# A chunked recurrent scan on one core, with the work of neighbouring chunks interleaved

### What does this kernel compute?

```python
def wkv_scan(r, decay, k, v, kk, b, s0, reverse):
...
    def step(s, inp):
        r_t, w_t, k_t, v_t, kk_t, b_t = inp
        sa = jnp.einsum('bhvk,bhk->bhv', s, -kk_t)
        s = s * w_t[:, :, None, :] + sa[..., None] * b_t[:, :, None, :] + v_t[..., None] * k_t[:, :, None, :]
        return s, jnp.einsum('bhvk,bhk->bhv', s, r_t)

    s, ys = lax.scan(step, s0, xs, reverse=reverse)
...
def wkv_bidir(prep, s0s):
...
    yf, sf = wkv_scan(r, df, kf, v, kk, bf, s0s[0], False)
    yb, sb = wkv_scan(r, db, kb, v, kk, bb, s0s[1], True)
    return yf + yb, sf, sb
```

### Which lines change?

Scores, turned rows, the first inverse and the first level's first product of chunk n+1 are issued within the levels of chunk n; outputs and state update of chunk n come after that first product. Arrays that both chunks now hold (the turned V and Q, the masked Q.K, the transposed inverse) get a second buffer in tables that are no longer read. The scores share accumulation bank 3 with the R products and the outputs; the solve goes to bank 2. GpSimd's program is unchanged.

```diff
@@ -1305,84 +1305,129 @@
 
 
 def rwkv_scan_pe(s, m):
+
     pe, sem = s.eng, s.sem
     n_lv = len(LEVELS)
     pe.wait_ge(sem["scan_start"], s.next("scan_start"))
     pe.wait_ge(sem["diff_out"], s.next("diff_out"))
-    for n in range(STEPS):
-        at = [slice(chunk_at(d, n) * C, chunk_at(d, n) * C + C) for d in range(2)]
-
-        def chunk(d, x, hp):
-            return (m.arr_v if x == "V" else m.arr[d][x])[:, hp, at[d]]
-
+
+    def chunk(n, d, x, hp):
+        c = chunk_at(d, n)
+        return (m.arr_v if x == "V" else m.arr[d][x])[:, hp, c * C:c * C + C]
+
+    def scores(n):
         for d in range(2):
+            if n:
+                pe.wait_ge(sem["mats"], s.next("mats"))
             for hp in range(HP):
-                for bank, w, lhs, rhs in ((1, 1, "B", "K"), (0, 0, "Q", "K")):
-                    ins = quad(pe, m.place(d, bank, w, hp), chunk(d, lhs, hp), chunk(d, rhs, hp))
+                for w, lhs in ((1, "B"), (0, "Q")):
+                    ins = quad(pe, m.place(d, 3, w, hp), chunk(n, d, lhs, hp), chunk(n, d, "K", hp))
             ins.then_inc(sem["scored"], s.one("scored"))
+
+    def turns(n):
         for d in range(2):
             for hp in range(HP):
                 for w, src in enumerate("VQ"):
-                    ins = turn_quad(pe, m, m.place(d, 2, w, hp), chunk(d, src, hp))
+                    ins = turn_quad(pe, m, m.place(d, 2, w, hp), chunk(n, d, src, hp))
             ins.then_inc(sem["rows_turned"], s.one("rows_turned"))
-        for lv, b in enumerate(LEVELS):
-            for d in range(2):
-                pe.wait_ge(sem["lt_out"], s.next("lt_out"))
-                pe.wait_ge(sem["joined" if lv else "masked"], s.next("joined" if lv else "masked"))
-                for hp in range(HP):
-                    ins = quad(pe, m.place(d, 0, 0, hp), m.lt(d, n_lv * n + lv)[:, hp, :], m.inv(d)[:, hp, :])
-                ins.then_inc(sem["u_done"], s.one("u_done"))
-            if lv == 0:
-                if n:
-                    pe.wait_ge(sem["y_out"], s.next("y_out", 2))
-                for d in range(2):
-                    for hp in range(HP):
-                        for w, lhs in enumerate("BQ"):
-                            ins = quad(pe, m.place(d, 3, w, hp), chunk(d, lhs, hp), chunk(d, "R", hp))
-                    ins.then_inc(sem["scored_r"], s.one("scored_r"))
-            if lv == 1:
-                for d in range(2):
-                    pe.wait_ge(sem["tok_out"], s.next("tok_out"))
-                    for hp in range(HP):
-                        ins = turn_quad(pe, m, m.place(d, 2, 0, hp), chunk(d, "B", hp))
-                    ins.then_inc(sem["b_rows"], s.one("b_rows"))
-            if lv == n_lv - 1:
-                for d in range(2):
-                    pe.wait_ge(sem["state"], s.next("state"))
-                    for hp in range(HP):
-                        quad(pe, m.place(d, 2, 0, hp), chunk(d, "K", hp), m.state(d)[:, hp, :],
-                             start=True, stop=False)
-                        ins = quad(pe, m.place(d, 2, 0, hp), m.mats_qk(d)[:, hp, :], m.tok_v(d)[:, hp, :],
-                                   start=False, stop=True)
-                    ins.then_inc(sem["z_done"], s.one("z_done"))
-            for d in range(2):
-                pe.wait_ge(sem["u_out"], s.next("u_out"))
-                for hp in range(HP):
-                    ins = quad(pe, packed(m.new_place(d, hp), b), m.u(d)[:, hp, :],
-                               picked(m.inv_t(d)[:, hp, :], b, 1 - d))
-                ins.then_inc(sem["n_done"], s.one("n_done"))
-            if lv == 2:
-                pe.wait_ge(sem["b_rows_out"], s.next("b_rows_out", 2))
-                ada_rows_pe(s, m, 0, 4 + n)
-            if lv == 3:
-                ada_turn_pe(s, m, 0, 4 + n)
+
+    def lower(n, lv):
+        for d in range(2):
+            pe.wait_ge(sem["lt_out"], s.next("lt_out"))
+            pe.wait_ge(sem["joined" if lv else "masked"], s.next("joined" if lv else "masked"))
+            for hp in range(HP):
+                ins = quad(pe, m.place(d, 0, 0, hp), m.lt(d, n_lv * n + lv)[:, hp, :], m.inv(d)[:, hp, :])
+            ins.then_inc(sem["u_done"], s.one("u_done"))
+
+    def join(n, b):
+        for d in range(2):
+            pe.wait_ge(sem["u_out"], s.next("u_out"))
+            for hp in range(HP):
+                ins = quad(pe, packed(m.new_place(d, hp), b), m.u(d)[:, hp, :],
+                           picked(m.inv_t(d, n)[:, hp, :], b, 1 - d))
+            ins.then_inc(sem["n_done"], s.one("n_done"))
+
+    def b_rows(n):
+        for d in range(2):
+            if n == 0:
+                pe.wait_ge(sem["tok_out"], s.next("tok_out"))
+            for hp in range(HP):
+                ins = turn_quad(pe, m, m.place(d, 2, 0, hp), chunk(n, d, "B", hp))
+            ins.then_inc(sem["b_rows"], s.one("b_rows"))
+
+    def scores_r(n, d):
+        if n:
+            pe.wait_ge(sem["y_out"], s.next("y_out"))
+        else:
+            pe.wait_ge(sem["masked"], d + 1)
+        for hp in range(HP):
+            for w, lhs in enumerate("BQ"):
+                ins = quad(pe, m.place(d, 3, w, hp), chunk(n, d, lhs, hp), chunk(n, d, "R", hp))
+        ins.then_inc(sem["scored_r"], s.one("scored_r"))
+
+    def keyed(n):
+        for d in range(2):
+            pe.wait_ge(sem["state"], s.next("state"))
+            if n + 1 < STEPS:
+                pe.wait_ge(sem["tok_out"], s.next("tok_out"))
+            for hp in range(HP):
+                quad(pe, m.place(d, 2, 0, hp), chunk(n, d, "K", hp), m.state(d)[:, hp, :], start=True, stop=False)
+                ins = quad(pe, m.place(d, 2, 0, hp), m.mats_qk(d, n)[:, hp, :], m.tok_v(d, n)[:, hp, :],
+                           start=False, stop=True)
+            ins.then_inc(sem["z_done"], s.one("z_done"))
+
+    def solve(n):
         for d in range(2):
             pe.wait_ge(sem["joined"], s.next("joined"))
             pe.wait_ge(sem["z_out"], s.next("z_out"))
             for hp in range(HP):
-                ins = quad(pe, m.place(d, 0, 0, hp), m.inv_t(d)[:, hp, :], m.z(d)[:, hp, :])
+                ins = quad(pe, m.place(d, 2, 1, hp), m.inv_t(d, n)[:, hp, :], m.z(d)[:, hp, :])
             ins.then_inc(sem["sa_done"], s.one("sa_done"))
-        pe.wait_ge(sem["mods_copied"], 5 + n)
+
+    def outputs(n):
         for d in range(2):
             pe.wait_ge(sem["sa_out"], s.next("sa_out"))
             for hp in range(HP):
                 y, new = m.place(d, 3, 0, hp), m.place(d, 3, 1, hp)
-                quad(pe, y, m.state(d)[:, hp, :], chunk(d, "R", hp), start=True, stop=False)
-                quad(pe, y, m.tok_v(d)[:, hp, :], m.mats_qr(d)[:, hp, :], start=False, stop=False)
+                quad(pe, y, m.state(d)[:, hp, :], chunk(n, d, "R", hp), start=True, stop=False)
+                quad(pe, y, m.tok_v(d, n)[:, hp, :], m.mats_qr(d)[:, hp, :], start=False, stop=False)
                 quad(pe, y, m.sa(d)[:, hp, :], m.mats_br(d)[:, hp, :], start=False, stop=True)
-                quad(pe, new, m.tok_q(d)[:, hp, :], m.tok_v(d)[:, hp, :], start=True, stop=False)
+                quad(pe, new, m.tok_q(d, n)[:, hp, :], m.tok_v(d, n)[:, hp, :], start=True, stop=False)
                 ins = quad(pe, new, m.tok_b(d)[:, hp, :], m.sa(d)[:, hp, :], start=False, stop=True)
             ins.then_inc(sem["s_done"], s.one("s_done"))
+
+    scores(0)
+    turns(0)
+    lower(0, 0)
+    for n in range(STEPS):
+        more = n + 1 < STEPS
+        if n:
+            outputs(n - 1)
+        join(n, LEVELS[0])
+        b_rows(n)
+        lower(n, 1)
+        scores_r(n, 0)
+        join(n, LEVELS[1])
+        scores_r(n, 1)
+        lower(n, 2)
+        pe.wait_ge(sem["tok_out"], s.next("tok_out", 2))
+        ada_rows_pe(s, m, 0, 4 + n)
+        join(n, LEVELS[2])
+        if more:
+            scores(n + 1)
+        lower(n, 3)
+        ada_turn_pe(s, m, 0, 4 + n)
+        join(n, LEVELS[3])
+        pe.wait_ge(sem["mods_copied"], 5 + n)
+        if more:
+            turns(n + 1)
+        lower(n, 4)
+        keyed(n)
+        join(n, LEVELS[4])
+        solve(n)
+        if more:
+            lower(n + 1, 0)
+    outputs(STEPS - 1)
     pe.wait_ge(sem["y_out"], s.next("y_out", 2))
 
 
@@ -1393,28 +1438,39 @@
     def copy(out, in_, scale=1.0):
         return act.activation(out, in_, ACT.Copy, scale=scale)
 
-    for n in range(STEPS):
+    def token_rows(n):
         for d in range(2):
             act.wait_ge(sem["rows_turned"], s.next("rows_turned"))
-            copy(m.tok_vq(d), m.half_bank(d, 2)).then_inc(sem["tok_out"], s.one("tok_out"))
-        for lv in range(n_lv):
-            for d in range(2):
-                act.wait_ge(sem["u_done"], s.next("u_done"))
-                copy(m.u(d), m.part(d, 0, 0)).then_inc(sem["u_out"], s.one("u_out"))
-            if lv == 1:
-                for d in range(2):
-                    act.wait_ge(sem["b_rows"], s.next("b_rows"))
```

(203 more changed lines are left out.)

### What did one profiled run look like?

How to read it: one execution, slowest core, us unless ns; L and a number is a source line. 1 busy time by engine, 2 the same in 40 slices (tenths; PEclk the granted TensorE clock), 3 DMA queues, 4 the chain that set the end, 5 groups by cost and what they waited for, 6 DMA issues and landing times.

```text
span 2353.7 us, 39762 instructions
## 1 busy us (share of the span) xinstructions
PE 2202.5 (94%) x17482; PEld 1745.2 (74%) x17482; DVE 1175.0 (50%) x2218; ACT 512.7 (22%) x1086; POOL 157.3 (7%) x180
## 2 busy tenths in 40 slices
PE   6999778997989999998999999999989999998998
PEld 3444478885478888785556666799978877788998
DVE  2264543445165555574556455278443353227884
ACT  2233532221010000002344344000002133302200
POOL 0003011221000000000212112000000000000000
PEclk9999999998989999998999999999989799999999
DMA  7221012221112235541222122335435422243543
GB/s 295 72 72 72 19 38 75 75 75 38 67 58 90 90 111 214 215 179 72 72 72 84 59 72 72 143 131 183 162 122 201 143 90 90 72 142 127 174 169 124
DMA packets 38100, 260.65 MB, mean 111 GB/s; under 512 B 4631, under 2 KB 6183, under 8 KB 7336
## 3 DMA queue, kind: packets, MB, share of 16 engines
q1 hardware_dynamic: 34416, 248.83, 29.1%
q10 hardware_dynamic: 2616, 6.11, 0.7%
q0 software_dynamic: 896, 3.18, 0.4%
HBM read 256.49 MB, written 1.08 MB: 109 GB/s over the span
## 4 chain that ended last, share of the span: by engine, by line
PE 50%; DVE 1%; ACT 0%; issue 0%; DVEq 0%; ACTq 0%
PE pairs L302 14%; PE pairs L1588 10%; PE pairs L180 10%; PE pairs L2528 4%; PE bank L302 3%; PE pairs L1717 1%; PE pairs L2482 1%; PE bank L1626 1%; PE bank L1691 1%; PE bank L2462 1%; PE bank L1681 1%; PE bank L1656 1%; PE bank L1665 0%; PE bank L2438 0%; PE bank L1683 0%
## 5 line engine op out<-in xcount | busy, mean ns | idle before, releaser
L180 PE MATMUL pairs<-h_sb,ring_sb 128*128 128x512 f32 (+1 forms) x1008 | 346.8, 506 | 9.9 <-DVE h_sb L1555 5.9
L180 PEld LDWEIGHTS pairs<-h_sb,ring_sb 128*128 128x128 f32 x1008 | 195.6, 195 | 159.7 <-issue 137.1
L1588 PE MATMUL pairs<-h_sb,ring_sb 128*128 128x512 f32 (+1 forms) x784 | 265.2, 494 | 2.5 <-ACT h_sb L553 2.5
L1588 PEld LDWEIGHTS pairs<-h_sb,ring_sb 128*128 128x128 f32 x784 | 147.7, 191 | 109.2 <-issue 98.8
L302 PE MATMUL pairs<-mid 128*128 128x128 f32 (+1 forms) x1232 | 182.1, 303 | 0.1
L302 PEld LDWEIGHTS pairs<-mid 128*128 128x128 f32 x1232 | 166.7, 193 | 8.6 <-issue 0.4
L322 DVE TENSOR_TENSOR mid<-ring_sb 128x512 f32<-128x512 f32 (+1 forms) x98 | 66.8, 682 | 165.1 <-DMA ring_sb<-weights 82.3
L180 PE MATMUL pairs<-big,ring_sb 128*128 128x256 f32 (+1 forms) x576 | 121.4, 376 | 3.4 <-DVE one L2654 2.8
L180 PEld LDWEIGHTS pairs<-big,ring_sb 128*128 128x128 f32 x576 | 109.0, 214 | 15.9 <-DVE one L2654 3.2
L302 PE MATMUL pairs<-h_sb,ring_sb 128*128 128x128 f32 (+1 forms) x736 | 108.7, 303 | 4.7 <-ACT h_sb L553 4.0
L1874 DVE SCALAR_TENSOR_TENSOR big<-pairs,vec_table,big 128x508 f32<-128x508 f32 (+3 forms) x128 | 76.8, 672 | 62.1 <-ACT big L1775 62.1
(11 more groups left out here) (466 smaller groups left out, 3464.7 us busy)
## 6 DMA issues: line engine op xcount, KB each, us to landing
ring_sb<-weights SPq DMA_DIRECT2D x237, 1024.0 KB, 4.8
x_sb<-tokens ACTq DMA_DIRECT2D x1, 2048.0 KB, 12.1
mid<-bias_table POOLq DMA_DIRECT2D x1, 1536.0 KB, 7.2
const_table<-consts ACTq DMA_DIRECT2D x1, 1410.0 KB, 7.1
mid<-bias_table POOLq DMA_DIRECT2D x1, 1024.0 KB, 11.6
out<-x_sb ACTq DMA_DIRECT2D x4, 256.0 KB, 2.6
lora_w<-lora ACTq DMA_DIRECT2D x1, 512.0 KB, 15.5
vec_table<-vectors SPq DMA_DIRECT2D x1, 285.0 KB, 22.0
```

The source lines that it names most:

```text
L180: last = pe.matmul(out, w[:, k, c, :], rhs(j * kt + k), start=(j == 0 and k == 0), stop=(j * kt + k == k_end - 1))
L1588: ins = pe.matmul(m.pairs[:, at % 2, c, 0:T], w[:, k, c, :], m.h[:, k, TOK - T:TOK], start=(k == 0), stop=(k == 7))
```

### What were the times without the change?

| | before |
|---|---|
| median of 3 runs | 2354.39 us (2354.37 to 2359.32) |
| profiled execution | 2355.68 us, span 2353.7 us |
| TensorE busy over the span | 2202.5 us, 94% |
| VectorE, ScalarE, GpSimd busy | 1175.0, 512.7, 157.3 us |
| granted TensorE clock, mean | 0.973 |
| scan, first to last matmul | 314.3 to 564.4 us |
| 407 to 438 us (one chunk's length): TensorE, VectorE, ScalarE, GpSimd busy | 28.76, 13.24, 7.85, 7.20 us |
| the projection's 40 matmuls in a chunk | about 2.9 us |

### What happened to the run time?

The edit saved 1.0% of the run time.

The changed kernel took 2332.93 us (median of 4 runs, 2330.4 to 2335.42) against 2354.38 us before: a ratio of 0.9899, 95% interval 0.9882 to 0.9915, so 21.5 us less. Times are medians of a kernel's executions on one core; one execution of one experiment's kernel (the outputs right after the solve) took 3282 us at a mean granted clock of 0.65 and is left out.

The account below looks back on a forecast made before the run. TensorE was taken to bound the scan: 27 us of work and small waits plus 1.2 us of gaps make 28.2 us a chunk, 3.1 us less in each of seven chunks, 22 us in all: 2332 us, range 2323 to 2343.

Parts of the forecast that it names:

- The floor: Scan, each chunk: 800 matmul instructions at 29 ns, 23.3 us, plus 2.9 us for the adaptive projection, make 26.2 us of TensorE issue.
- The head of the chunk: Scores and first inverse, whose masked products make TensorE wait 15.2 us over the scan, move behind the previous chunk's levels.
- The filler: Between the scan's levels: independent matmuls are placed where TensorE waits 8.3 us over the scan for the transposes.
- the next first level's cover of ScalarE's copy: End of a chunk: the next chunk's first level covers ScalarE's copy of the solve; no size of its own given.
- "issue" gaps: TensorE gaps in the scan waiting for no other engine, 27.2 us with weight loads; about 1.2 us a chunk kept.
- The undisturbed chunk: One overlapped scan chunk: 27 us of TensorE work and small waits, 28.2 us with the kept gaps.
- The feared side: In-order VectorE work between joins makes TensorE wait 4 us a chunk; scan grows some 8 us, 2362 us; slower given 0.04.
- later stages give the gain back: After the scan: later stages wait for weights and give most of the gain back; called weaker than the VectorE risk.

### Why was the prediction right?

**The main cause.** The scan was limited by TensorE standing between independent pieces of its own work, and the change filled those waits: the scan fell from 250.1 to 229.6 us, and the whole kernel by 21.5 us (2354.38 to 2332.93). In the scan, matmuls waited 7.2 us for GpSimd's masked scores and 8.3 us for VectorE's transposes before, and 0.3 and 1.1 us after. Each of the 21 waits that vanished also stretched the time between starts by about 0.19 us more than the idle time shown (0.97 us idle were 1.17 us of delay), 4 us. The rest were delays too short to show as idle, 0.15 to 0.35 us apiece: in one chunk of each trace they add up to about 1.5 us before and 0.5 us after, 8 us in eight chunks. That makes 14.1 + 4 + 8 = 26 us, less up to 5 us for a lowered clock, against 20.5 us measured. In the last chunk, which has no next one to fill its levels, two waits for the transposes are still there (0.49 and 0.57 us). The sum is an account of one trace of each kernel; that the waits are the cause was tested by putting two of them back and by giving VectorE more work. The change also moved the scores and the solve to other accumulation banks; no run tested that apart, and the account leaves little for it.

**The floor.** The forecast set 26.2 us of matmul issue a chunk as the floor and said TensorE would stay the limit. A new chunk at full clock took 27.7 us. Without 32 of a chunk's 800 scan matmuls (7.5 us in all; one of the three products of the outputs left out) the kernel took 2324.6 us, 8.4 less; with 6.6 us more of VectorE work it took 2332.2 us, no more than without, and a scan longer by 1.3 us at most once the clock is allowed for. So TensorE's issue is the limit of the new scan, and VectorE's chain isn't.

**The head of the chunk.** The forecast said that the reading of the scores and the first inverse, on the path before, would come off it. With the same 6.6 us of VectorE work put at the head of each chunk of the old kernel, that kernel went from 2353.7 to 2367.9 us, and the wait for GpSimd in a chunk from 0.97 to 1.87 us. Of the 11.8 us that its scan grew, 5.9 are this wait; most of the rest is a lower clock, 0.97 in the mean where it had been 1.00. With the first inverse of the next chunk made one level later in the new kernel, the scan took 236.2 us in place of 229.6: 5.3 us for a wait of TensorE before the next chunk's first products, 1.4 us because the scan began at the lower clock for longer.

**The filler.** The forecast said that independent matmuls between the levels take up the waits for transposes. With one such piece of 0.93 us moved to the other side of a level's second product, the kernel took 2340.2 us and the scan 235.1, 5.5 us longer, and the wait for transposes was back at that one place (0.58 us idle, 0.79 us lost a chunk).

**What did not matter.** The forecast counted the next first level's cover of ScalarE's copy among the gains. With the outputs issued right after the solve again the kernel took 2335.4 us, which can't be told from 2332.9, and the scan 227.6 us. The two gaps that this part closes are 0.18 us each, some 2.5 us in all, and in this trace shorter "issue" gaps hide them.

**The sizes.** The forecast was 28.2 us for each of the overlapped chunks, 22 us in all, and 2332 us. From one chunk's projection matmuls to the next chunk's the mean was 28.2 us, 2332.93 us at the end. That they agree so closely is luck: two terms inside were off and cancelled. The undisturbed chunk was 0.5 us shorter than forecast, 3.5 us over seven; the forecast kept 1.2 us of "issue" gaps a chunk, where the matmuls' idle came to 0.55 (4.4 us in eight). And the granted clock wasn't in the sum: it fell to 1.2 GHz in three stretches of the new scan, which took 5.05 us of full-clock work, 3.35 of it in the overlapped chunks and the rest in the last, and in none of the old scan from 320 us on. There is also a double count in how the forecast quoted the waits: its 15.2 us for GpSimd and 27.2 us of "issue" add weight loads to matmuls, where the matmuls alone waited 7.2 and 4.6 us. The sum stood, since it was made from the length of a chunk and not from those totals.

**The feared side.** The forecast's way to 2362 us was that VectorE, working in order, would hold TensorE by some 4 us a chunk through the state update and the next scores. (By its own terms, 28.2 + 4 against 31.3 us in seven chunks, that is 6 us more than before, not 8.) No such wait exists in the trace after, and the kernel with additional VectorE work shows that there was room left: 0.82 us a chunk more brought no new wait in any chunk behind another. Nor did later stages give the gain back: they took 1789.2 us before and 1789.5 after.

**Still open.** Which breaks in TensorE's work make the clock fall isn't known. It also fell in the old order with more VectorE work (0.97 over 231 us), so the new order is no condition for it. The executions of the changed kernel lie in two pairs, 2330.4 and 2330.5, 2335.4 and 2335.4 us, and the record doesn't show why: the mean granted clock was 0.967 and 0.965 in the fast pair, 0.967 and 0.968 in the slow one, so it wasn't higher where the kernel was faster.

### What carries over to other kernels?

When an engine that is the limit of a stage is 90% busy, write down its groups of instructions with the time from start to start, and compare with what their issue needs: the idle column leaves out delays below the pipeline's length, some 12 of 26 us here. Then place independent work of the next iteration exactly between a group and the group that waits for another engine's answer to it; 0.93 us of it in each chunk, on the wrong side of one product, gave back 5.5 us of 20.5. Lengthening an engine's chain by a harmless operation, in the old and in the new order, tells cheaply whether the chain is on the path, if the granted clock of both traces is compared too: here a lower clock made half of one such result.

### What did the runs show of the hardware?

**The clock.** TensorE's clock fell to 1.2 GHz behind short breaks in its work. In the changed kernel one "issue" gap of 1.00 us ended at 505.02 us, and at 505.2 us the clock fell:

```profile
500.00:505.00 5.00, 4.03 (x107) 3.86 (x104) 3.57 (x11) 0.95 (x3) 1.41 (x2) 1.00 0.75 298
```

From 505 to 510 us TensorE was busy 4.98 of 5 us at a mean clock of 0.66: the high busy share follows the fall. In the kernel with the late first inverse the clock is seen to fall inside a run of equal matmuls, 1.4 us after a gap of 2.14 us had ended:

```profile
398.52 0.50 PE L1288 MATMUL bank<-big,lt 64*64 64x64 f32 x9 [2.14 <-issue]
...
399.50 0.33 PE L1288 MATMUL bank<-big,mid 64*64 64x64 f32 x4
399.62 0.33 PE L1288 MATMUL bank<-big 64*64 64x64 f32 x4
...
400.88 0.52 PE L1288 MATMUL pairs<-big,mid 64*64 64x64 f32 x4
401.09 0.52 PE L1288 MATMUL pairs<-big 64*64 64x64 f32 x4
```

Four matmuls took 0.12 us from start to start, then 0.21. The Trainium skill's page "TensorE: Matmul & The Clock Gate" (section "Part 1: The HAM clock gate") says that the full clock is held by activity and lost by idleness. These traces agree in the direction: each of the 15 falls inside the scans of the eight traces came in or at most 2.8 us behind a break of 0.45 us or more. But most breaks of that size brought none. The old scan had them up to 1.01 us, and this stretch with two of them, and kept its 2.4 GHz:

```profile
350.00:355.00 5.00, 3.17 (x101) 2.95 (x100) 0.94 (x3) 0.97 (x3) 3.13 (x5) 1.00 0.02 3
```

**The gaps that wait for no engine.** The "issue" gaps, in the middle of a group of matmuls, occurred in every order of the work: 7 in the old scan and 8 in the new, up to 1.0 us long there and up to 2.1 us in the experiments (1.8 to 4.7 us in total). The traces show what they go with. Instructions come by a DMA queue of their own (q8 in the profile, packets of 16 KB, most of them 3.4 to 4.7 us apart in the new scan), and 34964 of the program's 39793 are TensorE's. Each of the 59 "issue" gaps in the scans of the eight traces ended 1.2 to 1.6 us after such a packet had arrived, and the packets behind gaps over 0.4 us had come late, 5.1 to 9.0 us after the one before. In one chunk of the changed kernel one started at 384.24 us and the next only at 391.49 us; in between weights for `ring_sb` (q1) held the DMA engines, from 385.28 to 391.50 us. From 385.5 to 391 us, and from 391 to 393 us:

```profile
q1 hardware_dynamic: 268, 2.02, 93.1%
...
q8 instruction: 1, 0.02, 3.0%
```

The packet took 0.96 us, and 1.41 us after its end TensorE's gap of 0.70 us was over (393.86 us). The gaps also stand at the same count of instructions and not at the same work: one before the 2336th matmul of the scan is in both kernels (0.90 and 0.70 us) and in all four experiments that reorder or load the new one without leaving matmuls out (0.23 to 2.14 us). So these gaps are most likely TensorE without instructions, because their packets stood behind the weights. That is read from times; no run moved the weights' transfer to test it.
